# Transposes of activation and slot rows: four 32-column identity products in place of one 128-wide transpose

**Profiler page.** One profiled execution on the slowest core, in us unless ns is written; L12 is line 12 of the kernel. 1 busy time (PEld: TensorE's weight loads), 2 busy tenths in 40 slices (PEclk: granted clock), 3 DMA queues, 4 the chain that ended last, 5 costly groups with the idle time before them and its releaser, 6 DMA issues.

```text
span 1599.8 us, 23456 instructions
## 1 busy us (share of the span) xinstructions
PE 1578.3 (99%) x9416; PEld 1319.6 (82%) x9416; DVE 1209.5 (76%) x810; ACT 985.4 (62%) x731; POOL 261.5 (16%) x245
## 2 busy tenths in 40 slices
PE   8999999999999999999999999999999999999998
PEld 8888889999988788788888888888888888888886
DVE  5556466655557756888888888888888888888897
ACT  6443444333454255777777777777777777777775
POOL 5599315200036106100000000000000000000100
PEclk9999999999999998999999999999999999999999
DMA  9544647865511285999999999999999999999993
GB/s 346 169 161 153 206 144 279 281 202 188 190 37 56 83 301 199 394 378 349 388 375 350 380 384 356 385 371 353 381 371 359 377 381 349 386 378 357 398 392 145
DMA packets 202142, 469.17 MB, mean 293 GB/s; under 512 B 7784, under 2 KB 20288, under 8 KB 202064
## 3 DMA queue, kind: packets, MB, share of 16 engines
q1 hardware_dynamic: 199872, 461.13, 79.7%
q0 software_dynamic: 2048, 6.88, 1.4%
q10 hardware_dynamic: 144, 0.07, 0.0%
HBM read 461.23 MB, written 15.21 MB: 298 GB/s over the span
## 4 chain that ended last, share of the span: by engine, by line
PE 95%; DVE 3%; ACT 1%; issue 1%; DMA 0%; ACTq 0%; DVEq 0%
PE PS L1707 92%; PE PS L1826 2%; DVE weights_lo L1251 1%; ACT weights_hi L875 0%; ACT c_padded L875 0%; PE PS L2141 0%; DVE residual L1251 0%; PE PS L2008 0%; DMA constants<-in_constants 0%; DVE scan L1251 0%; DVE states L1251 0%; DVE scan_tmp L1251 0%; PE PS L2105 0%; DVE act_rows L1251 0%; PE PS L1796 0%
## 5 line engine op out<-in xcount | busy, mean ns | idle before, releaser
L1251 DVE TENSOR_TENSOR weights_lo<-weights_raw,weights_hi 128x2048 fp32r<-128x2048 f32 (+1 forms) x419 | 963.3, 2308 | 264.5 <-ACT weights_hi L875 262.5
L875 ACT ACTIVATE weights_hi<-weights_raw 128x2048 fp32r<-128x2048 f32 (+1 forms) x419 | 800.9, 1912 | 364.2 <-PE PS L1707 354.9
L1707 PE MATMUL PS<-weights_hi,gathered_hi 128*128 128x512 f32 x896 | 355.4, 397 | 0.3 <-DVE gathered_lo L1588 0.3
L1707 PE MATMUL PS<-weights_hi,gathered_lo 128*128 128x512 f32 x896 | 354.3, 395 | 0.0
L1707 PE MATMUL PS<-weights_lo,gathered_hi 128*128 128x512 f32 x896 | 352.9, 394 | 0.0
L1707 PE MATMUL PS<-weights_hi,act_transposed_hi 128*128 128x512 f32 x624 | 253.0, 405 | 1.6 <-DVE weights_lo L1251 1.1
L1707 PE MATMUL PS<-weights_hi,act_transposed_lo 128*128 128x512 f32 x624 | 247.0, 396 | 0.0
L1707 PE MATMUL PS<-weights_lo,act_transposed_hi 128*128 128x512 f32 x624 | 245.8, 394 | 0.0
L1707 PEld LDWEIGHTS PS<-weights_hi,gathered_lo 128*128 128x128 f32 x896 | 168.2, 188 | 41.4
L1707 PEld LDWEIGHTS PS<-weights_lo,gathered_hi 128*128 128x128 f32 x896 | 168.3, 188 | 40.5
L1707 PEld LDWEIGHTS PS<-weights_hi,gathered_hi 128*128 128x128 f32 x896 | 168.2, 188 | 40.4 <-DVE gathered_lo L1588 0.4
(11 more groups left out here) (280 smaller groups left out, 1284.4 us busy)
## 6 DMA issues: line engine op xcount, KB each, us to landing
weights_raw<-in_moe_w_up SPq DMA_DIRECT2D x111, 1024.0 KB, 7.2
weights_raw<-in_moe_w_down SPq DMA_DIRECT2D x111, 1024.0 KB, 6.8
weights_raw<-in_moe_w_gate SPq DMA_DIRECT2D x110, 1024.0 KB, 7.3
weights_raw<-in_ret_w_in SPq DMA_DIRECT2D x24, 1024.0 KB, 6.5
weights_raw<-in_ffn_w_gate SPq DMA_DIRECT2D x14, 1024.0 KB, 5.2
weights_raw<-in_ffn_w_up SPq DMA_DIRECT2D x14, 1024.0 KB, 5.2
weights_raw<-in_ffn_w_down SPq DMA_DIRECT2D x14, 1024.0 KB, 4.9
weights_raw<-in_ret_w_out SPq DMA_DIRECT2D x8, 1024.0 KB, 4.8
```

The lines of the kernel that those rows point to most:

```text
L875: return nc.scalar.activation(o, i, ACT.Copy)
L1251: return nc.vector.tensor_tensor(o, a, b, op)
L1707: return nc.tensor.matmul(o, l, r, start=start, stop=stop)
```

**Old kernel.**

| what | value |
|---|---|
| measured, median of 3 | 1596.93 us |
| profiled execution, its own time | 1602.08 us |
| its span | 1599.8 us |
| PE (TensorE products) busy | 1578.3 us, 99% |
| PEld (weight loads) busy | 1319.6 us, 82% |
| DVE (VectorE) busy | 1209.5 us, 76% |
| ACT (ScalarE) busy | 985.4 us, 62% |
| chain that ended last, PE's share | 95% |
| granted TensorE clock, mean | 0.992 of full speed |
| HBM read | 461.23 MB |

**Task.**

```python
def _swiglu(h, w_gate, w_up, w_down):
    return (jax.nn.silu(h @ w_gate) * (h @ w_up)) @ w_down
...
def _moe(h, router, w_gate, w_up, w_down):
    ...
    logits = (xf @ router).astype(jnp.float32)
    top_logits, top_idx = lax.top_k(logits, TOP_K)
    gates = jax.nn.softmax(top_logits, axis=-1)
    ...
    def run_block(args):
        tok, e = args
        xb = x_pad[tok]
        return _swiglu(xb, w_gate[e], w_up[e], w_down[e])
...
for i in range(DEPTH):
    hn = _rmsnorm(h, norm_mix[i])
    mix = ...                  # retention (i = 0), S5 (i = 1)
    h = h + mix
    hn = _rmsnorm(h, norm_ffn[i])
    h = h + ffn                # dense (i = 0), experts (i = 1)
return _rmsnorm(h, norm_final)
```

**Modification.** Each of the two functions replaces a 128x128 transpose by four matrix products. The stationary operand of each is 32 columns of the rows, the moving operand is the float32 identity of 128 columns, and the output goes to a strip of 32 partitions of the same PSUM block. Tiles, semaphores and the order of the work stay as they are, and so do the kernel's other transposes. `mm` is `nc.tensor.matmul(o, l, r, start=start, stop=stop)`.

```diff
@@ turn_rows
                 for t, bank in enumerate(banks):
                     for ft in range(FT):
-                        ins = nc.tensor.transpose(PS[:, bank, ft * P:(ft + 1) * P],
-                                                  act_rows[:, t, ft * P:(ft + 1) * P], ident)
+                        for i in range(4):
+                            c = ft * P + 32 * i
+                            ins = mm(PS[32 * i:32 * i + 32, bank, ft * P:(ft + 1) * P],
+                                                      act_rows[:, t, c:c + 32], ident, True, True)
                 return ins
@@ turn_slots
                 for kt in range(KT):
-                    ins = nc.tensor.transpose(turned(kt), slot_rows[:, kt * P:(kt + 1) * P], ident)
+                    for i in range(4):
+                        c = kt * P + 32 * i
+                        ins = mm(turned(kt)[32 * i:32 * i + 32, :], slot_rows[:, c:c + 32], ident, True, True)
                 ins.then_inc(gathered, 1)
```

**Outcome.** The kernel now needs 3.4% more time.

With the change the kernel takes 1653.94 us (median of 4 runs, 1651.18 to 1655.5) against 1599.16 us before in the same rounds: a ratio of 1.0342, interval 1.0324 to 1.036, or 54.8 us more. The profiled execution has a span of 1649.0 us. The forecast was 1638 us, with a range up to 1650; it started from 1596.9 us before, the median of the earlier runs.

The account below looks back on a forecast made before the run. The prediction took TensorE to bound the kernel where most changed transposes stand. To 1596.9 us it added 37 us for the strip groups and 4 us for going to strips and back, giving 1638 us, range 1629 to 1650 us.

Parts of the forecast that it names:

- TensorE sets the end: Where most changed transposes stand, TensorE alone sets the time (105.00 of 105.00 us busy); added TensorE time lengthens the kernel almost one for one.
- a transpose costs 0.11 us and a group of four strips with 128 moving columns about 0.23 us: At the 312 changed transposes, each goes from 0.11 us to a 0.23 us group of four strips: 37 us more.
- going to strips and back: At 60 activation and 7 slot blocks, switching from full-width to strips and back adds 0 to 0.15 us each, 4 us in all.
- the group might be bound by issue: Rival: a 128-column strip group costs no more than 0.08 us, giving 1588 us; faster by over 0.3% had chance 0.02.

**Why the prediction was right in its direction and too low in its size.**

The cause: the change costs 54.8 us (ratio 1.0342, interval 1.0324 to 1.036), and TensorE pays all of it, in two parts. A block below is a run of four or eight turns of 128x128 between two weight units, a group the four strips that make one turn, and a stretch a run of strips with nothing else between them. About 34 us are the change from one-pass transposes to two-pass fp32 products (one and two records in the trace), 312 x (0.22 - 0.11) us for the 312 turns. About 21 us are the change of the array between full width and strips of 32 columns and back, once in each of 67 blocks, at 0.32 us a block. The first is shown by the kernel with full-width fp32 identity products in place of the strips: it takes 1635.31 us, 38.6 us above the kernel before (interval 34 to 44 us), and a block of four in its timeline costs 0.89 us, against 0.44 us before and 1.20 us with strips. The second is shown by two kernels with the same instructions, half of the turns by strips, that differ only in how often strips and full width alternate: with 78 stretches of strips 1637.57 us, with 156 of them 1659.97 us.

- That TensorE sets the end and added time there is added to the end: right. In the expert stage it is busy for 840 of 840 us before and after, an expert takes 6.6 us longer, and the blocks' prices come to as much: 7 x (1.20 - 0.44) + (2.08 - 0.87) = 6.5 us.
- That a transpose costs 0.11 us and a group of four strips with 128 moving columns about 0.23 us, because the strips overlap and share the streaming time of one fp32 product: right. The group measured 0.22 us, the full-width fp32 product also 0.22 us. This term was forecast at 37 us; the traces give 34 us. The forecast also gave each group 0.01 us of overhead, and read 0.129 us a group from eight groups of 64 columns in the trace of before, which took 1.03 us to the next start. Inside that stretch the groups follow one another every 0.112 us (six steps from 519.48 to 520.15 us), so eight of them are 0.90 us, and the other 0.13 us stand at its edges: part of the price that the next step put too low was in this row and was read as a price of the groups.
- That going to strips and back costs 0 to 0.15 us a block, 4 us in all: this is the step that failed. It measured 0.32 us at the edges of a block in the changed kernel, and 0.32 and 0.62 us for one and two stretches in the kernels with half the strips, so the term is 67 x 0.32 = 21 us. Its 17 us beyond the forecast, less the 3 us by which the groups came out cheaper, are the 14 us that the change cost more than forecast; with them the time is above the upper bound of 1650 us. The other 2 us of the miss are the kernel before itself, at 1599.16 us in the same rounds instead of the 1596.9 us that the sum started from. The trace of before had a hint: eight transposes between two strip stretches of the S5 stage, at 512.99 us, took 1.02 us to the next start, where eight between full-width products, at 525.81 us, took 0.79 us.
- That the group might be bound by issue and cost no more than 0.08 us, for 1588 us: this did not happen; eight records of 128 columns take 0.22 us, as long as two records at full width.

With these prices the four kernels come out at 34 + 21 = 55 us (54.8 measured), 312 x 0.11 = 34 us without strips (38.6; the stretches of its trace that hold the turns grew by 35.0), and, with 0.31 us for a stretch, 17 + 78 x 0.31 = 41 us with 78 stretches (40.8) and 17 + 156 x 0.31 = 65 us with 156 (63.2). From 78 to 156 stretches the time grew by 22.4 us, 0.29 us for each.

At the switch the loading of weights ahead of the product stops: the first strip load starts 0.36 us after the load before it has ended, together with its own product, and the first full-width load after the strips waits 0.20 us; with full-width fp32 products at the same place the load starts 0.24 us ahead of its product. What the array does in that time the traces don't show: the first strip product starts 0.33 us after the product ahead of it, whose record lasts 0.40 us (the ends of records are modelled), so the two records overlap. The Trainium skill, page "TensorEngine Tiling (Array Packing)", section "Tiling Modes", gives a reason: "Mode switching requires drain". This case's traces agree with it in that a switch costs time, 0.29 to 0.32 us for the way there and back; the drain itself, an array that runs empty, is not shown by any run here. The Trainium skill's same page, section "Restrictions", says that column tiling excludes the transpose mode for fp32 inputs, so that strips have to be ordinary products; no run here has such a transpose.

The spans of the two profiled executions differ by 49.2 us, less than the 54.8 us of the medians. The executions themselves took 1602.08 and 1651.18 us. Code that the change doesn't touch was faster in the second: from the transposes of `residual` after the retention to the first expert product it took 388.1 us instead of 394.1 us. The starts, and the windows from 598 to 614 us, before and then after:

```profile
220.16 2.07 PE L1806 MATMUL PS<-constants,residual 128*128 128x128 f32 x14
614.27 0.50 PE L1707 MATMUL PS<-weights_hi,gathered_hi 128*128 128x512 f32 x1 [0.26 <-DVE gathered_lo L1588]
598.00:614.00 16.00, 16.00 (x101) 15.92 (x99) 5.79 (x24) 1.90 (x9) 4.62 (x17) 0.68 0.00 1
...
224.09 2.18 PE L1806 MATMUL PS<-constants,residual 128*128 128x128 f32 x15
612.14 0.50 PE L1707 MATMUL PS<-weights_hi,gathered_hi 128*128 128x512 f32 x1 [0.26 <-DVE gathered_lo L1588]
598.00:614.00 16.00, 15.74 (x118) 15.23 (x116) 8.48 (x29) 4.98 (x13) 5.46 (x17) 0.89 0.02 8
```

Between 598 and 614 us the mean granted clock was 0.89 of full speed against 0.68: more of that stretch ran at the lower level, 1.2 GHz instead of 2.4, in the execution before. The blocks, not the spans, are therefore what was compared.

**What to carry to other kernels.**

Cutting a 128x128 transpose into strips gains nothing: the four strips cost as much as one full-width fp32 product (0.22 us), and that costs twice the transpose (0.11 us). Each stretch of strips between full-width products costs another 0.3 us on a TensorE-bound kernel, as much as nearly three transposes, so strip work is best gathered into few long stretches. When a small block is priced from a trace, read it from the start ahead of it to the second start behind it, and compare two block lengths, since the pace inside a long stretch doesn't show what its edges cost, and a stretch's total, shared out over its products, hides it in their price.

**What the runs showed of the hardware that was not expected.**

The change of shape costs about the same whether the neighbours of a stretch are float32r products (0.32 us) or fp32 transposes on one or both sides (0.62 us for two stretches), and taking away half of the strip products does not help if it doubles the stretches: 1659.97 us with 156 groups in 156 stretches, ratio 1.0404, against 1653.94 us with 312 groups in 67, ratio 1.0342. Going from one-pass transposes to two-pass products costs 0.11 us a turn and nothing more: the kernel with full-width products shows no price at the edges of a block (0.89 us for four products of 0.22 us).
